# Moving the expert-row sum behind a normalisation in a tile pipeline

**Trace summary.** One profiled execution on the slowest core, in us unless ns is written; L12 is line 12 of the kernel. 1 busy time (PEld: TensorE's weight loads), 2 busy tenths in 40 slices (PEclk: granted clock), 3 DMA queues, 4 the chain that ended last, 5 costly groups with the idle time before them and its releaser, 6 DMA issues. The chain is left out here.

```text
span 5378.6 us, 78209 instructions
## 1 busy us (share of the span) xinstructions
PE 5094.7 (95%) x25188; PEld 3499.3 (65%) x25566; DVE 3268.8 (61%) x6237; ACT 2190.6 (41%) x3309; POOL 628.2 (12%) x862
## 2 busy tenths in 40 slices
PE   7999999799999999999999999979998899999698
PEld 4666665466666666666666666646665688887365
DVE  5444445577777777777777777754557544443266
ACT  4222222354544445555555555333332533333244
POOL 0000000100000000000000000011100399100000
PEclk9999999899999999999999999989999999999899
DMA  8777777665655657777777777453332400000533
GB/s 283 236 253 235 247 242 217 198 202 179 188 192 179 201 170 235 233 231 235 238 239 237 241 234 236 153 190 140 130 115 99 126 7 7 7 7 9 192 110 107
DMA packets 437589, 938.21 MB, mean 174 GB/s; under 512 B 61152, under 2 KB 86176, under 8 KB 436640
## 3 DMA queue, kind: packets, MB, share of 16 engines
q1 hardware_dynamic: 374816, 774.40, 44.1%
q10 hardware_dynamic: 35328, 87.57, 5.1%
q0 software_dynamic: 27280, 74.02, 4.3%
HBM read 781.97 MB, written 155.98 MB: 174 GB/s over the span
## 5 line engine op out<-in xcount | busy, mean ns | idle before, releaser
L1420 DVE TENSOR_TENSOR w_lo_gate<-stage,w_hi 128x1024 bf16<-128x1024 f32 (+1 forms) x800 | 929.8, 1179 | 188.9 <-ACT w_hi L1289 132.0
L1289 ACT ACTIVATE w_hi<-stage 128x1024 fp32r<-128x1024 f32 (+1 forms) x800 | 791.4, 1017 | 557.0 <-PE GU L1108 299.3
L1105 PE MATMUL GU<-w_hi,x_hl 128*128 128x512 f32 x2048 | 860.8, 420 | 16.5 <-DVE x_hl L1425 10.5
L1106 PE MATMUL GU<-w_hi,x_hl 128*128 128x512 f32 x2048 | 811.7, 396 | 0.0
L1108 PE MATMUL GU<-w_lo_gate,x_bf 128*128 128x512 bf16 x1920 | 479.8, 380 | 7.7
L1105 PEld LDWEIGHTS GU<-w_hi,x_hl 128*128 128x128 f32 x2048 | 387.0, 189 | 132.3 <-issue 32.9
L1105 PE MATMUL Y<-w_hi,a_hl 128*128 128x512 f32 x1024 | 456.7, 446 | 1.7 <-DVE a_hl L1431 1.7
L1106 PEld LDWEIGHTS GU<-w_hi,x_hl 128*128 128x128 f32 x2048 | 388.0, 189 | 83.0
L1106 PE MATMUL Y<-w_hi,a_hl 128*128 128x512 f32 x1024 | 404.4, 395 | 0.0
L1108 PEld LDWEIGHTS GU<-w_lo_gate,x_bf 128*128 128x128 bf16 x2048 | 174.4, 98 | 254.5 <-issue 88.4
L2915 DVE TENSOR_REDUCE ntop<-SC 128x1 f32<-128x2048 f32 x64 | 146.7, 2292 | 268.0 <-PE SC L3028 268.0
(11 more groups left out here) (635 smaller groups left out, 9178.4 us busy)
## 6 DMA issues: line engine op xcount, KB each, us to landing
stage<-in_expert_w_gate_up_dram SPq DMA_DIRECT2D x512, 512.0 KB, 5.2
stage<-in_expert_w_down_dram SPq DMA_DIRECT2D x224, 512.0 KB, 5.5
mixer_stage<-w_in_lo SPq DMA_DIRECT2D x150, 512.0 KB
mixer_stage<-in_w_out_dram SPq DMA_DIRECT2D x65, 512.0 KB, 9.3
expert_rows<-zero_y SPq DMA_DIRECT2D x64, 512.0 KB
mixer_stage<-w_out_rows SPq DMA_DIRECT2D x64, 512.0 KB
b_gu<-in_expert_b_gate_up_dram ACTq DMA_DIRECT2D x128, 256.0 KB, 4.8
expert_rows<-acted ACTq DMA_DIRECT2D x64, 512.0 KB, 3.3
```

The lines of the kernel that those rows point to most:

```text
L1105: pe.matmul(out, high(k), w_high(k), start=(k == first), stop=False)
L1106: pe.matmul(out, low(k), w_high(k), start=False, stop=False)
L1289: act.activation(w_hi[:, c, ks, :], staged, ACT.Copy).then_inc(s["hi_done"], 1)
L1420: dve.tensor_tensor(w_lo[:, c, ks, :], staged, w_hi[:, c, ks, :], ALU.subtract).then_inc(s["lo_done"], 1)
```

**Starting point.**

| what | value |
|---|---|
| median of 3 runs | 5380.71 us (5378.22 to 5383.19) |
| the profiled execution's own time | 5380.71 us |
| its span in the profile | 5378.6 us |
| PE busy, whole span | 5094.7 us (95%) |
| DVE busy, whole span | 3268.8 us (61%) |
| ACT busy, whole span | 2190.6 us (41%) |
| POOL busy, whole span | 628.2 us (12%) |
| the phase of the change | about 3500 to 4180 us of the span |

**Reference program.**

```python
out = jnp.zeros_like(xt).at[tok].add(y)          # y: the experts' rows times their gates, 4 for each token
h = h + out
gate = jax.nn.sigmoid(rms_norm(h, norm_ple_w[l]) @ ple_gate_w[l])
h = h + gate * (p[l] @ ple_proj_w[l])
x2 = rms_norm(h, final_norm_w)
...
h = _rms_norm(x2, pre_norm_g[l])                 # second block
z = h @ w_in[l]                                  # 1024 -> 1984
```

**Patch.**

`finish` no longer calls `add_rows` for the next tile between the store of x2 and the computing of `rstd_2`. A new helper `combine` calls `add_rows` and then `scale_of`, and stands where `scale_of` alone stood: right after `finish`. So VectorE's order for a tile goes from x2, `add_rows`, `rstd_2`, `scale_of`, `norm_z` to x2, `rstd_2`, `add_rows`, `scale_of`, `norm_z`. The calls for tiles 0 and 1 stay as they were, the same instructions are issued as before, and no other engine's program is changed.

```diff
--- before.py
+++ after.py
@@ -2048,7 +2048,7 @@
                 inv_rms(dve, ch, rstd_h[:, :], ss_h[:, :], nt[:, :], D, NORM_EPS)
                 dve.tensor_scalar(rstd_h[:, :], rstd_h[:, :], 0.5, None, ALU.mult).then_inc(s["rstd_h_ready"], 1)
 
-            def finish(t, par, has_prev, meanwhile=((), ()), has_next=True):
+            def finish(t, par, has_prev, meanwhile=((), ())):
 
 
                 dve.wait_ge(s["tanh_done"], t + 1)
@@ -2061,12 +2061,14 @@
                 dve.scalar_tensor_tensor(h[:, par, :], h[:, par, :], rstd_3[:, :], gain_final[:, :],
                                          ALU.mult, ALU.mult).then_inc(s["x2_done"], 1)
                 low_weights(meanwhile[1])
-                if has_next:
-                    add_rows(t + 1, 1 - par)
                 dve.wait_ge(s["sumsq_2"], t + 1)
                 if has_prev:
                     dve.wait_ge(s["z_sb"], (t - 1) * len(Z_CHUNKS))
                 inv_rms(dve, ch, rstd_2[:, par:par + 1], ss_2[:, :], nt[:, :], D, EPS, s["rstd_2_ready"])
+
+            def combine(t, par):
+                add_rows(t, par)
+                scale_of(t)
 
             def norm_z(t, par):
 
@@ -2097,13 +2099,13 @@
             low_weights((5, 6, 7))
             add_rows(1, 1)
             low_weights((8, 9))
-            finish(0, 0, False, ((10,), (11,)), False)
+            finish(0, 0, False, ((10,), (11,)))
             scale_of(1)
             low_weights(range(12, 16))
             base = ch.n
             low_x2(0)
             finish(1, 1, False)
-            scale_of(2)
+            combine(2, 0)
             norm_z(0, 0)
             per = (ch.n - base) * 2
             dve.wait_ge(s["params"], 48)
@@ -2114,7 +2116,7 @@
                 for u in range(2):
                     low_x2(i * 2 + (u - 1))
                     finish(i * 2 + u, u, True)
-                    scale_of(i * 2 + (u + 1))
+                    combine(i * 2 + (u + 1), 1 - u)
                     norm_z(i * 2 + (u - 1), 1 - u)
                 assert ch.n == per, ch.n
             tt = lambda out, a, b, op: dve.tensor_tensor(out, a, b, op)
@@ -2199,14 +2201,14 @@
             steps()
             low_x2(TILES - 3)
             finish(TILES - 2, 0, True)
-            scale_of(TILES - 1)
+            combine(TILES - 1, 1)
             norm_z(TILES - 3, 1)
             powers()
             inputs_map()
             dve.wait_ge(s["g_ps"], TILES)
             into_states(range(0, 1))
             low_x2(TILES - 2)
-            finish(TILES - 1, 1, True, has_next=False)
+            finish(TILES - 1, 1, True)
             into_states(range(1, 3))
             norm_z(TILES - 2, 0)
             low_x2(TILES - 1)
```

**Effect.** Change in run time: +0.52%.

The changed kernel takes 5408.75 us (median of 5 runs, 5401.68 to 5415.56) against 5380.71 us before (5377.05 to 5383.19): 28.0 us more, a ratio of 1.0052 with a 95% interval of 1.0039 to 1.0066, which is 21 to 36 us.

A forecast was written before the change was run, and what follows sets the result against it. TensorE was taken as the bound: a release of h 3.5 us later, less 1.8 us of slack, stalls it some 1.7 us in 13 tiles, about 21 us over 5381, giving 5401 us, range 5391 to 5410 us.

The forecast's parts named there:

- What bounds the phase: Steady stretch: TensorE bounds it, busy 418.65 of 420 us at clock 1.00; VectorE's order matters only through TensorE's next input.
- The slack is a threshold: Turn of h on TensorE: a release 3.5 us later costs only what exceeds 1.8 us of slack, some 1.7 us.
- The stall comes back in each tile: Tiles 3 to 15: the chain to the release starts on TensorE, so the stall recurs 13 times, about 21 us.
- The size: Whole kernel: some 1.7 us in each of 13 tiles, about 21 us more, for 5401 us.
- the later start of the row sum: VectorE after x2: sum of squares until 3625.80, then a 2.25 us inverse root, start the row sum 3.5 us later.
- What the restart does: TensorE after each stall: the total is somewhat less than 21 us if its restart overlaps with the pipeline's drain.
- The gather: Gather of expert rows: starts 3.5 us later and is wanted later by as much, so it adds nothing.

**Why the time rose by 28 us, as predicted in kind and somewhat more in size.**

**The main cause.** The change puts VectorE's wait for ScalarE's sum of squares of x2, and the inverse root behind it, ahead of the sum of expert rows. The summed h is released 3.86 us later in a tile of the loop. TensorE turns it (transposes it) 1.84 to 1.91 us after the time at which it used to come, by ScalarE's start on the same h, and has nothing else to do in its program order. So each tile of the loop takes 2.03 us more, of which the trace shows 1.80 to 1.83 us as TensorE's wait, 22.9 us in 13 tiles, and the phase, from the first x2 to the last, grows from 540.2 to 565.6 us. With three of the four rows summed, h comes some 1.4 us sooner and the wait shrinks to 4.5 us in all; with two rows it is gone and the phase takes 540.1 us.

**What bounds the phase: right.** The prediction took TensorE as the bound, as it was busy 418.65 of 420 us in the steady stretch at a granted clock of 1.00, and VectorE's order as a matter of the release alone. When half of the row sum was left out of the changed kernel, VectorE had some 2.9 us less to do in each tile and the phase was no shorter than in the kernel before.

**The slack is a threshold: right.** The prediction let a delay of the release cost only what it exceeds 1.8 us by. With only the wait for the sum of squares moved ahead of the row sum, the sum started 1.62 us later and the kernel took 5372.21 us beside 5372.46 (ratio 1.0003, 0.9993 to 1.0013). With only an inverse root of an unused word put there, it started 2.63 us later, a tile of the loop took 0.81 us more and the kernel 7.8 us more. In the change it starts 3.86 us later and a tile takes 2.03 us more. The excess over 1.84 us is 0.79 and 2.02, over the 1.91 us of most tiles 0.72 and 1.95; what the tiles lost is that within 0.1 us. Neither part's cost can be read alone: 0 and 7.8 us do not add up to the change's 28, since the first part used up the slack.

**The stall comes back in each tile: right.** It was forecast for 13 tiles, since the chain from the gate product to the release of h starts on TensorE itself and moves along with it. The trace has 13 waits; the last, in the tile that is summed outside the loop, is shorter (1.14 us) and cost 1.36 us.

**The size: one term was too small.** The prediction had 1.7 us for each tile, which is 22 us in 13 tiles, and took off 1 us for a restart that might overlap: 21 us, for a time of 5401 us. The phase lost 25.4 us: 2.03 for each of 12 tiles and 1.36 in the last, less 0.2 in the first ones. The term that was too small is the later start of the row sum, put at 3.5 us and measured at 3.86. Of these, ScalarE's sum of squares with its handover takes 1.33 us from the end of x2, the root 2.28, an idle time ahead of the first row 0.17, where the loop has register work that used to run under x2, and 0.08 us is the overlap with the end of x2 that the row sum had before and lost. The prediction counted the sum of squares without its handover (1.19 us), the root as 2.25, and nothing ahead of the first row. With 3.86 in its place the prediction's own sum has 2.02 us for each tile, against 2.03 measured. The range held by little: the median lies 1.3 us inside its upper end, and 2.6 of the 28.0 us are not found in the phase of which the prediction speaks.

**What the restart does.** The prediction allowed that it might soften the stall; the traces show no such gain. The wait that the trace shows is 0.22 us less than what a tile loses, with the change (1.81 and 2.03 us), with the root alone (0.59 and 0.81) and with three of four rows summed (0.38 and 0.60). In an undisturbed tile the first weight load of the turn starts 0.21 us ahead of its first matmul (3622.83 and 3623.04 with the wait alone moved), and this matmul starts 0.16 to 0.17 us ahead of the modelled end of the chunk before. Behind a wait, load and matmul start together (3639.28), and the trace counts the wait only from that modelled end. That is 0.16 of the 0.22 us. The other 0.06 us lie between the turn's first matmul and the first one of the fourth chunk, 0.85 us apart for 0.79. Only these 0.06 us are added by the restart; the 0.16 us are a matter of where the trace starts to count. The Trainium skill, in "TensorE: Matmul & The Clock Gate", section "Step-by-step: what each phase is for", says that the engine pulls weight loads ahead of matmuls that are in flight, where the row groups do not conflict or the load goes to the background weight buffer. These rows agree with a load that runs ahead, and show that behind a semaphore wait it does not.

**The root is long although it does little.** Twelve instructions on one word per partition take 2.28 us, with a start every 0.19 us and 0.16 us of busy time each, against 1.28 us for a row of 1024 words. The Trainium skill, in "VectorE: DVE Perf Modes", section "The TRN2 errata — SBUF-src ops pay a fixed extra latency per instruction", says that VectorE's operations on SBUF pay a fixed extra cost for each instruction, which weighs most on small operands. The trace agrees that a small operation costs far more than its share: 0.16 us for one word, where 1024 words take 1.28.

**The gather: right.** It was expected to shift and to add nothing. In the changed kernel the sum waits for no transfer in any tile of the loop, and GpSimd waits 34 us for its next gather to be allowed, as it waited 35 us before.

**What stays open.** The phase explains 25.4 us, and the medians differ by 28.0 with an interval of 21 to 36. The profiled execution of the changed kernel (5412.73 us) is itself 4 us above the median, and it is longer than the one before by another 5.4 us ahead of the phase's first x2 and 1.3 us behind the last. Among the waits ahead of it, TensorE waited 20.2 instead of 15.4 us for staged weight rows to arrive in the first thousand microseconds, in code that the change leaves alone. The traces of the four further kernels, all from one chip, speak against the changed code as the cause. The changed kernel with three and with two rows summed has its first x2 at 3553.7 and 3554.0 us and waits 12.1 and 12.8 us for those rows; the kernel before with the wait moved and with the root added has it at 3554.7 and 3556.7 us and waits 12.8 and 12.7. Executions differ there by some us; why was not tested.

**What to carry to other kernels.**

On an engine that is off the critical path, the order of its work is still free only within the slack of what it releases to the busy engine. Measure that slack, from the release to the consumer's first instruction (here 1.63 us to the first weight load and 1.84 us to the first matmul), and keep the releases that the busy engine wants soonest ahead of the values that are wanted a tile later. Moving a wait for a third engine ahead of such a release costs the engine's idle time as well as its work, and what exceeds the slack is paid again in every tile.

**What the runs showed of the hardware.**

A stall of TensorE costs more than the wait that the trace shows on its matmuls: 0.22 us more in each tile of the loop in three kernels, whose shown waits are 1.81, 0.59 and 0.38 us. Of these, 0.16 us are the overlap with the modelled end of the work before, and 0.06 us lie between the matmuls that waited and the next ones. The weight load, which runs 0.21 us ahead of its matmul without a wait, starts together with it behind one. Waits of about 1.81 us in each period of 38.69 us left the granted clock at 1.00.
